# Bias strips of heads 2 to 11 read from four copies of their tables in HBM instead of one

**Profile.** How to read it: one execution, slowest core, us unless ns; L and a number is a source line. 1 busy time by engine, 2 the same in 40 slices (tenths; PEclk the granted TensorE clock), 3 DMA queues, 4 the chain that set the end, 5 groups by cost and what they waited for, 6 DMA issues and landing times.

```text
span 414.8 us, 7808 instructions; the slowest of 8 cores (408.3 to 414.8 us)
## 1 busy us (share of the span) xinstructions
PE 400.1 (96%) x3095; PEld 375.2 (90%) x3095; DVE 194.5 (47%) x497; ACT 132.2 (32%) x259; POOL 144.5 (35%) x201
## 2 busy tenths in 40 slices
PE   8999999999799999999899999999999999999993
PEld 7889999899688989997898897899999999999993
DVE  3888556869668756691233147013323333220002
ACT  4884142243344534574334306414000000020000
POOL 7904389591653697274155000042000000002220
PEclk9999999999899999999999999999999999999998
DMA  7989898999999999999999997248887788777401
GB/s 212 319 267 291 173 166 234 154 323 169 338 240 197 180 180 204 306 319 308 322 329 325 326 346 286 103 164 273 281 300 273 277 292 298 278 284 271 184 0 54
DMA packets 22171, 102.10 MB, mean 246 GB/s; under 512 B 4732, under 2 KB 7640, under 8 KB 13836
## 3 DMA queue, kind: packets, MB, share of 16 engines
q1 hardware_dynamic: 18576, 85.71, 64.3%
q0 software_dynamic: 3392, 15.85, 18.4%
q10 hardware_dynamic: 168, 0.06, 0.1%
HBM read 91.90 MB, written 14.45 MB: 256 GB/s over the span
## 4 chain that ended last, share of the span: by engine, by line
PE 60%; DMA 30%; ACT 4%; SPq 3%; POOL 1%; issue 1%; DVE 1%; DVEq 0%; ACTq 0%; POOLq 0%
PE bank L738 30%; DMA raw<-w_dram 14%; PE bank L722 10%; PE bank L1041 10%; PE bank L884 6%; DMA vs<-vs_dram 5%; DMA strip<-o_scratch_dram 4%; DMA x_all<-x_dram 3%; DMA ks_T<-ks_dram 3%; ACT w_hi L1057 1%; SPq L460 1%; SPq L441 1%; PE bank L1010 1%; PE bank L803 1%; PE bank L822 1%
## 5 line engine op out<-in xcount | busy, mean ns | idle before, releaser
L738 PEld LDWEIGHTS bank<-xn,raw 128*128 128x128 f32 x832 | 96.5, 190 | 1.0 <-issue 1.0
L738 PE MATMUL bank<-xn,raw 128*128 128x136 f32 x832 | 96.8, 279 | 0.6 <-issue 0.6
L682 POOL TENSOR_SCALAR xn<-xT,vec 128x136 f32<-128x136 f32 x24 | 18.1, 753 | 184.1 <-DVEq L1556 184.0
L722 PE MATMUL bank<-h,w_hi 128*128 128x356 f32 (+1 forms) x384 | 80.4, 327 | 0.1
L722 PEld LDWEIGHTS bank<-h,w_hi 128*128 128x128 f32 x384 | 65.0, 191 | 2.2 <-issue 1.6
L396 POOL TENSOR_TENSOR w_lo<-raw,w_hi 128x1024 fp32r<-128x1024 f32 x18 | 43.0, 2393 | 45.9 <-ACT w_hi L1057 45.8
L1057 ACT ACTIVATE w_hi<-raw 128x1024 fp32r<-128x1024 f32 x30 | 31.5, 1054 | 57.9 <-PE bank L722 29.8
L722 PE MATMUL bank<-h,w_lo 128*128 128x356 f32 (+1 forms) x192 | 49.3, 325 | 0.0
L738 PE MATMUL bank<-mixT,raw 128*128 128x136 f32 x352 | 41.9, 280 | 1.1 <-DMA raw<-w_dram 1.1
L738 PEld LDWEIGHTS bank<-mixT,raw 128*128 128x128 f32 x352 | 41.3, 190 | 1.3 <-DMA raw<-w_dram 1.3
L1041 PE MATMUL bank<-gated,raw 128*128 128x136 f32 x352 | 40.9, 279 | 0.0
(11 more groups left out here) (203 smaller groups left out, 540.3 us busy)
## 6 DMA issues: line engine op xcount, KB each, us to landing
raw<-w_dram SPq DMA_DIRECT2D x63, 1024.0 KB, 7.3
ks_T<-ks_dram POOLq DMA_DIRECT2D x5, 768.0 KB, 11.4
out_ks_dram<-ks_T SPq DMA_DIRECT2D x5, 768.0 KB, 16.5
vs<-vs_dram POOLq DMA_DIRECT2D x1, 3840.0 KB, 22.8
out_vcs_dram<-vs SPq DMA_DIRECT2D x5, 768.0 KB, 12.6
strip<-e_scratch_dram POOLq DMA_DIRECT2D x12, 256.0 KB, 10.5
x_all<-x_dram SPq DMA_DIRECT2D x8, 356.0 KB, 9.5
out_ck_dram<-ck_dram SPq DMA_DIRECT2D x3, 768.0 KB
```

Of the source, the lines that this page charges most:

```text
L682: pool.tensor_scalar(xn2[:, k, :], xT[:, k, :], vec[:, gain + k:gain + k + 1], None, ALU.mult)\
L722: last = pe.matmul(out[:, 0:cn], wt[i][:, w], rhs[:, kc, part, c0:c0 + cn], start=kc == 0 and m == 0, stop=kc == KC - 1 and m == 2)
L738: last = pe.matmul(out[:, 0:OT], w[:, kc * P:(kc + 1) * P], rhs[:, kc, 0:OT], start=kc == 0, stop=kc == KC - 1)
```

**Old kernel.**

- time, median of 3 runs: 419.88 us (419.11 to 420.98)
- the profiled execution's own time: 416.74 us
- its span, slowest core (core 4): 414.8 us
- spans of cores 0 to 7: 413.9, 409.8, 408.3, 413.7, 414.8, 411.4, 410.0, 411.2 us
- mean granted TensorE clock of cores 0 to 7: 0.991, 0.998, 0.998, 0.993, 0.992, 0.995, 0.998, 0.998
- TensorE busy (matmul): 400.1 us, 96% of the span
- VectorE, ScalarE, GpSimd busy: 194.5, 132.2, 144.5 us
- moved by DMA: 102.10 MB, mean 246 GB/s

**Computes.**

```python
DILATED_BRANCHES = ((128, 1), (512, 4), (2048, 16))      # (window, dilation)

def mixer(xp):                                          # prompt, 1024 tokens, d_model 1024, 12 heads of 64
    q, k, v, a, g = split(rmsnorm(xp, norm_mix_g) @ w_in)
    for window, dil in DILATED_BRANCHES:                # keys at distances 0, dil, ..., window
        s = q @ k.T * ATT_SCALE + table[t5_bucket(distance)][head]
        p, lse = masked_softmax_stats(s)                # branch outputs are weighted by exp(lse)
    ...
    x += concat(attention, conv_module(a, g)) @ w_out
x += cross_attend(rmsnorm(x), memory)                   # 256 memory tokens, 4 heads of 256
x += swiglu(rmsnorm(x))                                 # d_ff 2816
y = rmsnorm(x)                                          # also returned: keys, values, conv inputs, memory keys and values
```

**Modification.** Behind the issue of the first two strips, GpSimd writes each of the two strip tables three more times to scratch (one transfer for each table, 12 heads x 3 copies), counted by a new semaphore `tabs_more`. Ahead of the first bias GpSimd waits until these writes have landed. SyncE waits for the same semaphore ahead of the twelve `d_strip` reads. The strips of heads 0 and 1 are read as before; those of heads 2 to 11 take 32 rows from each of the four copies, which lie 30 KB (`e_scratch`) and 15 KB (`o_scratch`) apart. The number of rows, their lengths and the bytes of a strip stay the same.

```diff
+STRIP_COPIES = 4
...
                 if n == SLICE["K", 2] // 2:
                     sp.wait_ge(tabs_stored, 48)
+                    sp.wait_ge(tabs_more, 32)
                     for head in range(NH):
                         sp.dma_start(d_strip[head * NI:(head + 1) * NI, :],
...
             def load_strip(head):
                 i = head % 2
                 for name, length, a, n in (("e_scratch", E_LEN, 0, E_STRIP), ("o_scratch", O_LEN, E_STRIP, O_STRIP)):
-                    pool.dma_start(strip[i][:, a:a + n], bass.AP(tensor=A[name].tensor, offset=head * length,
-                                                                 ap=[[1, P], [1, n]])).then_inc(strip_in[i], 16)
+                    rows = P // STRIP_COPIES
+                    src = bass.AP(tensor=A[name].tensor, offset=head * length,
+                                  ap=[[NH * length + rows, STRIP_COPIES], [1, rows], [1, n]] if head >= 2 else [[1, P], [1, n]])
+                    pool.dma_start(strip[i][:, a:a + n], src).then_inc(strip_in[i], 16)
...
             load_strip(0)
             load_strip(1)
+            for t, name, length in ((e_tab, "e_scratch", E_LEN), (o_tab, "o_scratch", O_LEN)):
+                more = bass.AP(tensor=A[name].tensor, offset=NH * length,
+                               ap=[[length, NH], [NH * length, STRIP_COPIES - 1], [1, length]])
+                pool.dma_start(more, t[:, :].unsqueeze(1).broadcast_to([NH, STRIP_COPIES - 1, length])).then_inc(tabs_more, 16)
             low_part(pool, lo_by_pool, ("K", 1))
             low_part(pool, lo_by_pool, ("V", 1))
+            pool.wait_ge(tabs_more, 32)
             build_bias(0, 0)
             build_bias(0, 1)
...
-SCRATCH = {"g_scratch": (NH, GL), "e_scratch": (NH, E_LEN), "o_scratch": (NH, O_LEN)}
+SCRATCH = {"g_scratch": (NH, GL), "e_scratch": (STRIP_COPIES, NH, E_LEN), "o_scratch": (STRIP_COPIES, NH, O_LEN)}
```

More of the change, by code:

```diff
@@ L324, in layer_step @@
         w_loaded = sems("w_loaded", RAW + MORE + 2)
-        tabs_stored, strip_in = sem("tabs_stored"), sems("strip_in", 2)
+        tabs_stored, tabs_more, strip_in = sem("tabs_stored"), sem("tabs_more"), sems("strip_in", 2)
         dstrip_in, vs_in, mem_in, cm_in = map(sem, ("dstrip_in", "vs_in", "mem_in", "cm_in"))
@@ L574, in _ @@
             for t, name in ((g_tab, "g_scratch"), (e_tab, "e_scratch"), (o_tab, "o_scratch")):
-                pool.dma_start(A[name], t[:, :]).then_inc(tabs_stored, 16)
+                pool.dma_start(A[name] if t is g_tab else A[name][0], t[:, :]).then_inc(tabs_stored, 16)
             pool.wait_ge(tabs_stored, 48)
```

**Effect.** The edit cost 0.8% of the run time.

The change took 423.19 us (median of 7 runs, 421.92 to 424.47) where the kernel before took 419.11 us on the same chip (7 runs): a ratio of 1.008, 95% interval 1.0041 to 1.012. The ratio is estimated from the single executions and is not the quotient of the two medians, which is 1.010. It is slower, by some 0.8%. Beside the kernel before on another chip it came to 1.016 (1.0099 to 1.0221). Some executions run in a slower state with a lower clock on some cores, and the times and ratios leave them out, so that the change on the other chip has three of its six left.

The account below looks back on a forecast made before the run. Between about 38 and 112 us TensorE sets the pace, with the DMA engines nearly full. 419.9 - 4.0 (stall removed) + 2.5 (added waiting) = about 418.4 us, range 412.5 to 424.

Parts of the forecast that it names:

- The DMA time saved: Second queue's strip reads: a third to a half of at most 22 us, some 8 us of all engines, most before 105 us.
- from DMA time to time: Slow cores, near 105 us: the DMA time saved is enough to remove the stall, giving -4.0 us.
- the one stall and clock dip of the slowest core near 105 us: TensorE, slowest core: 2.29 us idle at 104.7 us, then 4 us at clock 0.57, worth about 1.7 us more.
- cores without this stall: Cores without the stall near 105 us: spans of 408.3 to 411.4 us, against 414.8.
- which wait ends last: Waiting added behind the copies: first bias at perhaps 55 us, GpSimd held for d_strip until about 66, low part comes close.
- the d_strip reads and the next weight pair: SyncE: d_strip reads move from 36.40 to 55 us; with 5.77 us of issue, the weight pair from 52.52 to about 62.
- the delay: Waiting added by copies queued behind both first strips: 0 to 4 us on every core, 2.5 likeliest.
- the low part that TensorE wants at 82.81 us: GpSimd waits for d_strip until about 66 us, so this low part comes close to its use.
- The other side: Copies near 58 us, d_strip near 70, low part some 3 us late, clock dip, strips no faster: about 424; slower 0.35.

**Why the prediction was wrong.**

The prediction was a little faster, 418.4 us, with slower at 0.35. The kernel became slower by 0.8% (ratio 1.0041 to 1.012), 423.19 us. The time lies inside the stated range, but the direction was missed.

**The main cause.** The three further copies are issued at 39 to 42 us, behind the first two strips, and land near 50 us, and two engines wait for them. SyncE holds the twelve reads of `d_strip` (the source of the sample tokens' bias) and the weight pair behind them; GpSimd holds the first bias, the next strips and the first key block. With the same two transfers issued near 23 us instead, and nothing else altered, neither wait holds anything and the kernel took 416.90 us against 416.04 for the kernel before on the same chip (1.003, interval 0.9997 to 1.0062), while the change as it is came to 1.008 and, on another chip, 1.016 (1.0099 to 1.0221). The mean span of a core was 1.1 us above that of the kernel before with the early copies, and 4.9 us above it with the change on the other chip. Either wait alone goes with a loss. The kernel before with only the d_strip reads held until the second strip had landed took 1.0087 of its time (1.0054 to 1.012), though there the longest waits, 4.1 to 6.6 us on three cores, stood at the weight pair near 110 us, where the change has none. The change without SyncE's wait took 1.0113 (1.0048 to 1.0177), with GpSimd's wait then ending near 56 us instead of 50.

**The DMA time saved came, somewhat larger than forecast.** The prediction took some 8 us of all DMA engines from the strips, most of it ahead of 105 us. The packets of the second queue took 71.1 us of all sixteen engines before and 61.0 after in the mean of the eight cores, 10.1 us less, about half of it (32.7 to 27.6 us) ahead of 105 us.

**The step that failed first: from DMA time to time.** The prediction turned that saving into -4.0 us, by removing the one stall and clock dip of the slowest core near 105 us. After the change no core has that stall, as forecast: over all profiles a stall of over 0.45 us stood there on 9 of 24 cores where the strips were read from one copy, and on none of 40 where they were read from four. But with the copies early, cheap reads and no late waits, the ratio was 1.003 and no gain.

One reason stood in the kernel before. The prediction set the slowest core against "cores without this stall" of 408.3 to 411.4 us, but the stall stood on cores 3 and 4 alone, and core 0 spanned 413.9 us without it, so that taking away this stall alone would have left 413.9 of 414.8 us. Core 0 lost its time at a later weight pair:

```profile
204.68 3.58 PE L738 MATMUL bank<-mixT,raw 128*128 128x136 f32 x16 [2.33 <-DMA raw<-w_dram]
```

Five cores before waited 1.05 to 2.33 us there, with a dip of the clock to 0.50 on core 0. After the change, and with the early copies, none does; with the strips read from one copy and the rest of the change kept, two cores did (0.88 and 1.38 us). So the cheap reads seem to take away more than the one stall of the forecast. The other reason is that new waits take its place. The first key block, behind the four-copy strips in GpSimd's queue, landed 13.1 us after its issue in the mean with the early copies instead of 9.9, and TensorE waited 0.9 to 3.3 us for it on six cores. Why the block lands later behind cheaper reads is not settled; two pairs of kernels show that it does, with the d_strip reads early (13.1 against 9.9 us) and late (18.2 and 16.7 against 14.3 us). It is not so at every moment: with d_strip early and the block issued some 5 us later, near 64 us, it landed in 9.0 and 8.7 us behind four-copy reads. The 264 added tiny packets of a strip, ahead of the block in the same queue, are a candidate that no run tested by itself.

**The step that failed second: which wait ends last.** The prediction saw that the d_strip reads and the next weight pair would move (from 36.40 to 55 and from 52.52 to 62 us; measured on the slowest core, 49.90 and 56.65), and priced the delay by the first bias and by the low part that TensorE wants at 82.81 us. Neither held TensorE: the first bias began at 49.8 us in the mean against 51.7 before, since the strips no longer shared the engines with d_strip, and on the slowest core the low part was ready 10 us before its use. TensorE came there 11.0 us later than on that core before (94.64 against 83.64 us), so on the old timetable this low part, ready at 84.4, would have been close, as the prediction said. What was late stood in no row of the prediction: the first block of the sample's keys. It is issued behind the strips of heads 2 and 3, and had landed 0.5 to 2.2 us before its use in the kernel before. Beside the late d_strip reads and the weight pair it took 13.4 to 21.6 us instead of 9.0 to 10.8, and TensorE waited 2.2 to 9.4 us for it on six cores, with the granted clock at 0.50 behind the longest wait, worth some 2.6 us more. The delay had been priced at 2.5 us; TensorE's own waits between 45 and 112 us rose from 0.7 to 5.7 us in the mean of a core (4.0 on the other chip), before the clock.

Two queues of different engines slow each other here: SyncE's reads, moved by 13 us, changed the time to landing of the key block on GpSimd's queue from 9.9 to 12.2 us in the mean with no other edit. The Trainium skill, "DMA: Bandwidth & Descriptors", section "Issuing engines are not separate DMA queues", says that transfers started by SyncE, ScalarE or GpSimd run on the same 16 DMA engines and interleave. The traces agree.

**The other side had the right time and the wrong mechanism.** The way to slower that the prediction named, late copies, a late low part and no gain from the reads, gave 424 us. The time was 423.19, and that it came so near is luck: the reads were cheaper, and on seven cores TensorE waited for no low part over 0.3 us. On core 6, one of the four longest, it did, but at other low parts than the one named: the strips ahead of them landed up to 26.2 us after their issue, and TensorE waited 2.75 us at 157 us and 0.90 us at 178.

**A term that was missing: GpSimd's two added issues.** They take 0.63 and 0.59 us right ahead of its two low parts, and on four cores the low parts became one block of some 4.7 us. A VectorE operation of 0.29 us took 5.18 us beside it on core 4, and TensorE waited 2.3 to 2.8 us on the four. With the copies issued behind the low parts (and SyncE's wait out) these waits fell to under 0.9 us on every core; what they cost in time was not settled, since the copies then landed later and the ratio was 1.0133 against 1.0113. The issues are not the whole cause: with the copies issued near 23 us, and none ahead of the low parts, three cores had the same block and waits of 1.6 to 2.1 us, and why they have it there is open.

Wherever the low parts were one block, in any kernel, this VectorE operation took 4.1 to 5.3 us; on core 4 it ended 0.14 us after the block. The Trainium skill, "SBUF — State Buffer", section "Who interferes with whom", says that a VectorE instruction with two inputs in SBUF contends with a GpSimd instruction that reads SBUF. The trace agrees, as both inputs of this VectorE operation and of GpSimd's low parts lie in SBUF. The same section of the Trainium skill calls the pair of ports that the two share an exclusive lock. Which of the two came first the trace does not settle: it has the VectorE operation begin 0.36 us ahead of the block and still end behind it.

**What to carry to other kernels.**

When a transfer is moved behind a wait, follow what then shares the DMA engines with it, and look for the next transfer in either queue whose landing was only just ahead of its use: here the first key block had 0.5 to 2.2 us of slack, and the chain that ended last on the slowest core of the kernel before already ran through the second one, which landed 11.43 us after its issue. DMA time saved was no time saved here, where TensorE is 96% busy; look first at which stalls it would remove, on how many cores, and what the next longest core waits for. Data that a later stage needs is best written as soon as it exists: the same copies issued near 23 us instead of 39 to 42 took away most of their cost.

**What the runs showed of the hardware.**

Reading 128 overlapping rows from one place of a few KB cost the DMA engines more than reading them from four places 30 KB apart: 0.33 to 0.36 us against 0.23 to 0.24 for a packet of 4,096 bytes (a row of 2 KB, read and written) in the mean of eight cores, in three profiles of the one kind and five of the other, and 14.1 to 15.0% against 17.2 to 18.7% of the slowest core's span for the whole queue in the same profiles. A source pattern of three levels also brought 2,640 more packets of 8 and 24 bytes for the ten strips, and an issue of 0.7 us on GpSimd where the pattern of two levels took 0.55.
